# An encoder step with routed experts: empty row fetches released earlier in the last job, row sums turned in pairs, weight loads held for the first row fetch

**Profiler page.** How to read it: one execution, slowest core, us unless ns; L and a number is a source line. 1 busy time by engine, 2 the same in 40 slices (tenths; PEclk the granted TensorE clock), 3 DMA queues, 4 the chain that set the end, 5 groups by cost and what they waited for, 6 DMA issues and landing times.

```text
span 1831.8 us, 29682 instructions
## 1 busy us (share of the span) xinstructions
PE 1775.1 (97%) x10304; PEld 1573.2 (86%) x10304; DVE 1417.9 (77%) x1898; ACT 1159.5 (63%) x1535; POOL 56.9 (3%) x69
## 2 busy tenths in 40 slices
PE   8999999999999999979999999999999999999966
PEld 7999999999998999957888888888888888888855
DVE  8564567666675736549999999999999999999964
ACT  5454445333354534448887888888878888888853
POOL 3000000000000000000000000000000000000030
PEclk9999999999999999989999999999999999999987
DMA  9344544454443434458999999999999999999980
GB/s 339 132 160 137 197 151 142 165 178 161 162 159 145 139 116 161 161 221 325 381 357 378 380 375 369 366 391 368 364 388 369 378 370 362 394 369 370 394 327 26
DMA packets 75360, 495.76 MB, mean 271 GB/s; under 512 B 8443, under 2 KB 12539, under 8 KB 18188
## 3 DMA queue, kind: packets, MB, share of 16 engines
q1 hardware_dynamic: 69200, 472.68, 68.2%
q0 software_dynamic: 4736, 17.55, 2.9%
q10 hardware_dynamic: 1340, 4.37, 0.6%
HBM read 482.88 MB, written 11.69 MB: 270 GB/s over the span
## 4 chain that ended last, share of the span: by engine, by line
PE 90%; DMA 3%; DVE 2%; issue 2%; ACT 2%; POOL 1%; ACTq 0%; POOLq 0%; DVEq 0%
PE psum L2064 16%; PE psum L1882 12%; PE psum L1884 12%; PE psum L1883 12%; PE psum L2044 11%; PE psum L2046 10%; PE psum L2045 10%; DMA bias<-token_rows,slot_row 2%; PE psum L2054 1%; DVE w_lo L1146 1%; ACT w_hi L730 1%; PE psum L1742 1%; PE psum L2023 0%; DMA token_rows<-h_tok 0%; PE psum L1758 0%
## 5 line engine op out<-in xcount | busy, mean ns | idle before, releaser
L1225 DVE TENSOR_TENSOR w_lo<-ring,w_hi 128x1024 fp32r<-128x1024 f32 x448 | 540.8, 1224 | 42.8 <-ACT w_hi L815 22.1
L815 ACT ACTIVATE w_hi<-ring 128x1024 fp32r<-128x1024 f32 x448 | 472.0, 1064 | 88.6 <-PE psum L2046 70.8
L1146 DVE TENSOR_TENSOR w_lo<-ring,w_hi 128x1024 fp32r<-128x1024 f32 x218 | 266.3, 1224 | 240.2 <-ACT w_hi L730 240.1
L730 ACT ACTIVATE w_hi<-ring 128x1024 fp32r<-128x1024 f32 x218 | 230.5, 1060 | 329.4 <-PE psum L1884 325.4
L2044 PE MATMUL psum<-w_hi,h_hi 128*128 128x512 f32 x896 | 361.6, 404 | 0.8 <-issue 0.6
L2046 PE MATMUL psum<-w_hi,h_lo 128*128 128x512 f32 x896 | 351.5, 392 | 0.0
L2045 PE MATMUL psum<-w_lo,h_hi 128*128 128x512 f32 x896 | 350.6, 391 | 0.0
L1882 PE MATMUL psum<-h_hi,w_hi 128*128 128x288 f32 x1104 | 329.8, 299 | 0.0
L1883 PE MATMUL psum<-h_lo,w_hi 128*128 128x288 f32 x1104 | 325.6, 295 | 0.0
L1884 PE MATMUL psum<-h_hi,w_lo 128*128 128x288 f32 x1104 | 324.6, 294 | 0.0
L1225 DVE TENSOR_TENSOR w_lo<-spare,w_hi 128x1024 fp32r<-128x1024 f32 x224 | 270.0, 1223 | 39.7 <-ACT w_hi L815 32.4
(11 more groups left out here) (304 smaller groups left out, 2152.4 us busy)
## 6 DMA issues: line engine op xcount, KB each, us to landing
ring<-in_e_w SPq DMA_DIRECT2D x224, 1024.0 KB, 7.2
spare<-in_e_w SPq DMA_DIRECT2D x112, 1024.0 KB, 7.4
ring<-in_w_in SPq DMA_DIRECT2D x55, 1024.0 KB, 4.8
ring<-in_w SPq DMA_DIRECT2D x33, 1024.0 KB, 4.7
ring<-in_w_branch SPq DMA_DIRECT2D x12, 1024.0 KB, 4.7
ring<-in_w_out SPq DMA_DIRECT2D x8, 1024.0 KB, 4.7
sum_rows<-bias SPq DMA_DIRECT2D x7, 512.0 KB, 8.6
sum_rows<-bias ACTq DMA_DIRECT2D x6, 512.0 KB, 5.7
```

The source lines that it names most:

```text
L730: nc.scalar.activation(dst, src, ACT.Copy).then_inc(rounded, 1)
L815: nc.scalar.activation(w_hi[turns.buffer(c)][:, :], expert_ring[s][:, c % 2 * CHUNK_W:(c % 2 + 1) * CHUNK_W], ACT.Copy).then_inc(rounded, 1)
L1146: nc.vector.tensor_tensor(low, src, high.bitcast(f32), ALU.subtract).then_inc(split, 1)
L1225: nc.vector.tensor_tensor(w_lo[buf][:, :], expert_ring[s][:, c % 2 * CHUNK_W:(c % 2 + 1) * CHUNK_W], w_hi[buf][:, :].bitcast(f32), ALU.sub ...
```

**Starting point.**

- median of 3 runs: 1838.12 us (1832.96 to 1838.19)
- the profiled execution: 1833.54 us, its span 1831.8 us
- busy share of TensorE, VectorE, ScalarE, GpSimd: 97%, 77%, 63%, 3%
- chain that ended last: TensorE 90%, DMA 3%, VectorE 2%
- from 1752 to 1771 us: VectorE busy 17.84 of 19.00 us, DMA share 1.02, 420 GB/s
- first job's row numbers (`slot_row`, L1511): written from 807.39 us, 0.15 us
- first job's first matmul: 818.28 us
- silu table load (L1002): 822.4 us, 1.28 us; the silu starts at 825.5 us
- `xg_lo` on VectorE (L1119, 128x288): 520 ns median; 8 in 6.38 us from 4.75 us, beside GpSimd's L668 from 4.06 to 10.39 us
- wait of L2077 (last down product): 1.1 us, for `hid_lo`

**Computes.**

```python
logits = h @ w_router + b_router
top_v, top_i = lax.top_k(logits, 2)
combine = einsum('...k,...ke->...e', softmax(top_v), one_hot(top_i, 8))
for e in range(8):
    term = combine[..., e:e+1] * ((silu(h @ w1[e]) * (h @ w3[e])) @ w2[e])     # 1024 -> 3584 -> 1024
    y = term if y is None else y + term
```

**Modification.** The increment of `slot_row_ready` that releases the empty fetches moves from the end of turn 2 of the last job to the end of turn 0; `sums_stored`, which releases the sum fetches, stays in turn 2. The eight tiles of sums are transposed and added in pairs: two after each of four stages of the last turn. In the first job's turn 1 the loads of ring slots 0 and 1, and with them every later load of the queue, wait also for the first row fetch. A dummy silu is placed right after the router's exponential on ScalarE.

```diff
@@ loads (SyncE), turn_loads
                     elif turns.first and t == 1 and m < 2:
                         sp.wait_ge(split, LEAD_CHUNKS + 2 * m + 2)
+                        sp.wait_ge(gathered, 16)
@@ ScalarE, ahead of the first job
             nc.scalar.activation(rs[:, 5, :], rs[:, 4, :], ACT.Exp).then_inc(gap_exp, 1)
+            nc.scalar.activation(primed[:, :], eps[:, :], ACT.Silu)
@@ VectorE, turn_work
                 hidden_low(0)
                 if last:
-                    add_sums(0, 1, 2)
+                    add_sums(0, 1)
                 low_chunks(10, 11)
...
                     drained_chunks(low_chunks, 5)
-                    add_sums(3, 4, 5, 6, 7)
+                    add_sums(2, 3, 4, 5)
                 if not last:
                     low_chunks(14, 15)
                 hidden_low(1)
+                if last:
+                    add_sums(6, 7)
                 if t == 1:
                     turned_spread(following is None)
                     if following:
                         hot_rows(*following)
+                if t == 0 and following is None:
+                    nc.vector.memset(top[0:1, 0:1], 0.0).then_inc(slot_row_ready, MAX_JOBS)
                 if t == 2 and not following:
                     dve.wait_ge(y_stored, turns.value(96, 16))
-                    nc.vector.memset(top[0:1, 0:1], 0.0).then_inc(slot_row_ready, MAX_JOBS)
                     nc.vector.memset(top[0:1, 1:2], 0.0).then_inc(sums_stored, 1)
@@ TensorE, turn_work
                 turn_hidden(0)
-                if ending:
-                    turn_sums(2)
                 if t == TURNS - 1 and not last:
                     turn_rows(1)
                 unit_rows(1)
                 if ending:
-                    turn_sums(3, 4)
+                    turn_sums(2, 3)
                 if t == 0 and boundary:
                     pe.wait_ge(y_rows_ready, turns.value(0, 2))
                 unit_down(10, 0, first=(t == 0))
                 if ending:
-                    turn_sums(5, 6)
+                    turn_sums(4, 5)
                 turn_hidden(1)
                 if ending:
-                    turn_sums(7)
+                    turn_sums(6, 7)
```

**Estimate beforehand.** TensorE, busy for 97% of the span, was taken as the bound, so only its waits could give time. 14.2 + 3.0 + 5 + 0.4 + 2.6 - 2.5 = about 23 us off 1838: 1814 us, range 1805 to 1823.

**Effect.** The edit saved 1.2% of the run time.

| | before | after |
|---|---|---|
| median | 1836.18 us, 4 runs (1832.96 to 1838.19) | 1812.99 us, 4 runs (1812.17 to 1813.76) |
| ratio, 95% interval | | 0.9876 (0.9861 to 0.989): 1.2% faster |
| span of the profiled execution | 1831.8 us | 1810.4 us |
| first row fetch: row numbers written, fetch starts | 807.39, 811.11 us | 807.24, 808.34 us |
| first matmul of the first job | 818.28 us | 815.42 us |

The account below looks back on a forecast made before the run.

Parts of the forecast that it names:

- the 14.2 us wait goes: Last turn: with the empty fetches released two turns earlier, adds end near 1751 us, before TensorE asks at 1771; 14.2 us.
- turning in pairs takes away the 3.0 us wait for a bank: Third transposed tile of the sums: pairs give VectorE half a unit to empty the two banks; 3.0 us.
- most of the 1.1 us wait before the last product: Before the last down product: filling the 1.1 us wait with a pair gives 0.4 us.
- about 5 us of half-rate matmuls come back: After the long stall: granted clock falls, twelve-odd us of matmuls ran at half rate; about 5 us should return.
- the first fetch starts 2.6 us earlier: First gap: with weight loads held back, the row fetch starts about 2.6 us earlier than 811.1 us.
- the earlier silu table load is worth nothing: ScalarE's silu table: it loads while TensorE works, so moving it gains zero.
- the adds beside a busy VectorE cost 2.5 us: GpSimd's 6.9 us of adds run beside VectorE, 94% busy; cost 2.5 us, scaled from operations stretching 0.52 to 0.80 us.
- The way to a slower kernel that the prediction named: Adds block VectorE 6.9 us, fetches starve weight loads 11.7 us, stall halves clock 10 us: near 1843 us; slower 0.02.
- The third part: In the prediction's slower case: the stall halves the clock for some 10 us more.

**Why the prediction was right in its total and wrong in one cost.**

The main cause: in the kernel before, TensorE stood 14.2 us in the last turn, because the adds of the result rows were queued behind four empty row fetches. With the release of these fetches moved two turns ahead that wait is gone; with the whole change but this it is back (15.1 us). The early release alone makes 0.63% (ratio 0.9937), the sums turned in pairs alone 0.32% (0.9968) and the weight loads held for the first row fetch alone 0.22% (0.9978); all together, with the silu table load, make 1.24% (0.9876), some 23 us, of which the release is about half.

- That the 14.2 us wait goes, since the adds are done long before TensorE asks: right. They ended at 1755.1 us, and TensorE came at 1774.8 us without waiting.
- That turning in pairs takes away the 3.0 us wait for a bank, and most of the 1.1 us wait before the last product: right. Neither 3.0 us nor more than 0.2 us of the other is left.
- That about 5 us of half-rate matmuls come back because the long wait is gone: nearly right in size, 5.8 us, and too simple in its reason. Before, there were three low stretches, behind the waits of 14.2, 3.0 and 1.1 us, costing 2.3, 2.4 and 1.1 us (the same matmuls after: 1.72 and 4.53 us against 1.03 and 2.89; 7.99 against 5.57; 4.43 against 3.36). With the early release alone, where the long wait goes and the short ones stay, 4.6 us of clock came back; with the pairs alone, where the long wait stays and the short ones go, 2.9 us. Together they gave 5.8 and not 7.5, as the shares overlap: either was enough for the last stretch, and the middle one was halved by the release and went wholly with the pairs.
- That the first fetch starts 2.6 us earlier: right in this profile (TensorE's wait fell from 8.4 to 5.7 us, and the first matmul came 2.9 us earlier). With the release alone and with the pairs alone, where the weight loads are not held, the wait was 10.3 and 10.9 us, and in the five profiles with held loads 5.6 to 5.7, so the hold also takes away a delay that varies.
- That the earlier silu table load is worth nothing: in line with the profiles. It now runs at 804.6 us while ScalarE is idle, and before it ran while TensorE was still at work on what the silu needed. It was not run by itself, but from the first row fetch to the last real one it takes 773.2 us with held loads alone and 773.1 us with the whole change.
- That the adds beside a busy VectorE cost 2.5 us: this step failed. The middle of the last job, from the last real row fetch until TensorE wants the sums, grew by 6.5 us. The size had been scaled from short operations that had stretched from 0.52 to 0.80 us. Here each split of 1.21 us was held up for nearly a whole add and took 3.01 to 3.40 us, and VectorE, already 94% busy, had no room to catch up. With the adds cut to one column 5.2 of the 6.5 us were gone; with half of the sum fetches left out 1.6. The second part, a weight load that took 14.6 us beside the fetches, had been left out of the sum and named only where the prediction says how the kernel could become slower.

The Trainium skill, "SBUF — State Buffer", section "Who interferes with whom", says that a VectorE instruction with two inputs in the on-chip memory contends with a GpSimd instruction that reads it, and that the ports they share are an exclusive lock. The trace agrees: splits and adds alternate, with starts 2.9 to 3.3 us apart, where alone they take 1.21 and 2.3 us. By that rule the cost would have been put, by estimate, near the adds' 6.9 us less the 1.2 us in 19 that VectorE was idle before, so about 6 us, and the time near 1817 us.

That the total came out is in part luck: the cost, 4.0 us too small, was mostly made up by gains taken too small: 0.8 us of clock, 0.4 us in the gap, 0.9 us of transposes that now fill a wait, and 0.5 us in the last reduction, 2.6 us in all. The sum had been 22.7 us; the two spans differ by 21.4. (Taken from 1838, the sum gives 1815 and not 1814.)

The way to a slower kernel that the prediction named (the adds block VectorE, the fetches starve the weight loads, the stall halves the clock, 1843 us) did begin: VectorE lost 6.2 us to the adds, and a weight load was late. But the clock stayed at 1.00 through the stalls of 0.6 to 1.7 us that followed, and the late loads reached TensorE with some 1.6 us. The third part was near: with the early release alone a stall of 2.4 us at the same place was followed by 4 us at a granted clock of 0.50. (1814 and the terms of 6.9, 11.7 and 10 us give the 1843, but the 1814 already hold 2.5 us of the first.)

**What to carry to other kernels.**

When work is moved from a stall into a busy stretch, look up who else is busy there: an add on GpSimd that was free beside an idle VectorE cost 5.2 us beside one that was 94% busy, because the two alternated, and the price was nearer to the whole length of the moved operations (6.9 us) than to the share of it that had been taken (2.5 us). Look for the granted clock behind every wait of TensorE, short ones too; taking away only a 3.0 us and most of a 1.1 us wait gave back 2.9 us of clock as well. And where a chain starts with a small dependent transfer, large loads that are not needed yet can be issued behind it; here that alone was worth 0.22%.

**What was not expected of the hardware.**

- VectorE's split and GpSimd's add, both with two inputs in the on-chip memory, took full turns: 3.01 to 3.40 us for the one and 3.08 to 3.37 us for the other, against 1.21 and 2.3 us alone.
- A wait of 1.1 us before the last product was followed by a stretch at the lower clock level (0.56 over 3.9 us) in the kernel before and with the hold alone, but not with the release alone; waits of 0.6 to 1.7 us in the middle of the last job left it at 1.00 after the change, while with the release alone, where one of them was 2.4 us, it was 0.82 over the corresponding 19 us. What decides this is open.
- A 1 MB weight load took 14.6 us beside six indirect fetches, twice the median of 7.2 us. The Trainium skill, "Trainium Kernel Development and Optimization", section "Key Constraints", says that transfers issued from the queues of SyncE, ScalarE and GpSimd all run on the same 16 DMA engines and interleave; the trace agrees, with the late load coming from another queue than the fetches.
